# Router logits by token tile, and the experts' register values behind the one-hot rows

### What is the reference?

```python
def moe(u, router_w, router_b, w1, w3, w2):
    s = jax.nn.sigmoid((u @ router_w).astype(jnp.float32))      # (256, 16)
    sb = s + router_b
    group_score = jnp.sum(lax.top_k(grouped(sb), 2)[0], -1)     # 4 groups of 4 experts
    best = jnp.argmax(group_score, -1)
    _, idx = lax.top_k(jnp.where(in_group(best), sb, -jnp.inf), TOP_K)   # TOP_K = 2
    sel = jnp.take_along_axis(s, idx, -1)
    wts = sel / jnp.sum(sel, -1, keepdims=True) * ROUTE_SCALE
    gates = jnp.sum(one_hot(idx) * wts[..., None], -2)
    out = 0
    for e in range(N_EXPERTS):
        out = out + gates[..., e:e + 1] * ((silu(u @ w1[e]) * (u @ w3[e])) @ w2[e])
    return out
```

### What does the change do?

The logits are made tile by tile: those of tile 0 between the second and the third group of tile 1's transposes, those of tile 1 behind the last group. Each part has 16 matmuls with 128 moving columns where there were 16 with 256. On VectorE the operations that make `starts` stand behind the one-hot rows instead of ahead of them, and the signal that SyncE and ScalarE wait for before they load from `starts` is `hot_gates` instead of `onehot`.

```diff
--- before.py
+++ after.py
@@ -591,7 +591,7 @@
             expert(0, 0, True)
             with sp.Fori(1, N_EXPERTS) as e:
                 expert(e, e, False)
-            sp.wait_ge(*step("onehot"))
+            sp.wait_ge(*step("hot_gates"))
             with sp.If(sp.value_load(starts[0:1, ROUNDS * N_EXPERTS:ROUNDS * N_EXPERTS + 1]) > WIN):
                 for r in range(1, ROUNDS):
                     with sp.Fori(r * N_EXPERTS, (r + 1) * N_EXPERTS) as n:
@@ -964,7 +964,7 @@
                 act.wait_ge(sem("hot_t"), s + 1)
                 nc.scalar.activation(hotT[:, 2 * s:2 * s + 2, :], split(bank[6 + s][:, :], 2, LAT), ACT.Copy).then_inc(
                     sem("hot_t_out"), 1)
-            act.wait_ge(*step("onehot"))
+            act.wait_ge(*step("hot_gates"))
 
             def expert(n, first):
                 start = act.value_load(starts[0:1, bass.ds(n, 1)], min_val=0, max_val=PAIRS)
@@ -1461,6 +1461,12 @@
                 V(nc.vector.tensor_tensor(t2, oh, excl, ALU.mult))
                 V(nc.vector.tensor_reduce(pair_at[i], t2, AX.X, ALU.add))
 
+            for tt in range(LT):
+                at_ = [pair_at[i][:, tt:tt + 1] for i in range(2)]
+                V(nc.vector.tensor_scalar(hot[:, tt], iota, at_[0], None, ALU.is_equal))
+                V(nc.vector.scalar_tensor_tensor(hot[:, tt], iota, at_[1], hot[:, tt], ALU.is_equal, ALU.add),
+                  "onehot" if tt else None)
+
             nc.vector.tensor_scalar(late, cnt, float(WIN), None, ALU.is_gt)
             nc.vector.tensor_scalar(mid, off, float(WIN - PAIRS), None, ALU.add)
             V(nc.vector.tensor_scalar(base, base, float(-WIN - PAIRS), None, ALU.add))
@@ -1474,12 +1480,6 @@
             nc.vector.tensor_copy(starts[:, N_EXPERTS:2 * N_EXPERTS], mid[0:1, :])
             nc.vector.tensor_copy(starts[:, 2 * N_EXPERTS:3 * N_EXPERTS], late[0:1, :])
             V(nc.vector.tensor_copy(starts[:, 3 * N_EXPERTS:], most[0:1, :]))
-
-            for tt in range(LT):
-                at_ = [pair_at[i][:, tt:tt + 1] for i in range(2)]
-                V(nc.vector.tensor_scalar(hot[:, tt], iota, at_[0], None, ALU.is_equal))
-                V(nc.vector.scalar_tensor_tensor(hot[:, tt], iota, at_[1], hot[:, tt], ALU.is_equal, ALU.add),
-                  "onehot" if tt else None)
             for tt in range(LT):
                 for i, dst in enumerate((hotg[:, tt], hot2)):
                     V(nc.vector.tensor_scalar(dst, iota, pair_at[i][:, tt:tt + 1], gate[i][:, tt:tt + 1],
@@ -2034,6 +2034,15 @@
                         last = mix_step(wo_pieces[i][1], tt, c, woring[i % 5][:, BANK * c:BANK * (c + 1)])
                     last.then_inc(sem("mix_mm"), 1)
 
+            def router(tt):
+
+                pe.wait_ge(sem("u_t_out"), 4 * tt + 4)
+                for k in range(KT):
+                    last = nc.tensor.matmul(bank[4][0:N_EXPERTS, tt * P:(tt + 1) * P], rwt[:, k, :],
+                                            uT[:, k, tt * P:(tt + 1) * P], start=(k == 0), stop=(k == KT - 1),
+                                            skip_group_check=True)
+                return last
+
             for tt in range(LT):
                 for n in range(4):
                     if n % 2 == 0:
@@ -2044,12 +2053,10 @@
                         last = nc.tensor.transpose(bank[n][:, k * P:(k + 1) * P],
                                                    ub[:, tt, (4 * n + k) * P:(4 * n + k + 1) * P], ident)
                     last.then_inc(sem("u_t"), 1)
-            pe.wait_ge(sem("router_in"), 32)
-            pe.wait_ge(sem("u_t_out"), 8)
-            for k in range(KT):
-                last = nc.tensor.matmul(bank[4][0:N_EXPERTS, 0:LAT], rwt[:, k, :], uT[:, k, :], start=(k == 0),
-                                        stop=(k == KT - 1))
-            last.then_inc(step("logits")[0], 1)
+                    if tt and n == 1:
+                        pe.wait_ge(sem("router_in"), 32)
+                        router(0)
+            router(1).then_inc(step("logits")[0], 1)
             pe.wait_ge(*step("logits_out"))
             for tt in range(LT):
                 last = nc.tensor.transpose(bank[5][:, N_EXPERTS * tt:N_EXPERTS * (tt + 1)],
```

### Where does the old version spend its time?

One profiled execution on the slowest core, in us unless ns is written; L12 is line 12 of the kernel. 1 busy time (PEld: TensorE's weight loads), 2 busy tenths in 40 slices (PEclk: granted clock), 3 DMA queues, 4 the chain that ended last, 5 costly groups with the idle time before them and its releaser, 6 DMA issues.

```text
span 1622.9 us, 47440 instructions
## 1 busy us (share of the span) xinstructions
PE 1528.7 (94%) x21652; PEld 1181.2 (73%) x21652; DVE 612.1 (38%) x951; ACT 247.3 (15%) x516; POOL 114.2 (7%) x180
## 2 busy tenths in 40 slices
PE   5989999999999999999999994999999999999986
PEld 2147445656876488999984442699999999999973
DVE  4755666554029864766622137100100000010015
ACT  2011000000014554212101012200010000001002
POOL 0002222221000011112100000000000000000000
PEclk9989999999999996999969996999999999999988
DMA  9989999997130010000035715099999999999921
GB/s 358 423 304 390 331 341 331 371 352 244 52 130 1 1 58 2 4 4 4 4 120 208 268 40 207 22 373 369 379 400 399 389 392 398 401 380 401 400 110 52
DMA packets 95978, 381.98 MB, mean 235 GB/s; under 512 B 12946, under 2 KB 45969, under 8 KB 66817
## 3 DMA queue, kind: packets, MB, share of 16 engines
q1 hardware_dynamic: 77266, 313.25, 49.4%
q0 software_dynamic: 18432, 67.12, 11.2%
q10 hardware_dynamic: 176, 0.05, 0.0%
HBM read 378.26 MB, written 2.13 MB: 234 GB/s over the span
## 4 chain that ended last, share of the span: by engine, by line
PE 88%; DVE 5%; DMA 4%; issue 2%; ACT 1%; SPq 0%; DVEq 0%; ACTq 0%
PE bank L2099 21%; PE bank L1603 18%; PE bank L1786 11%; PE bank L2130 10%; PE bank L1977 6%; PE bank L1606 3%; DMA arena<-in_mod_w_dram 3%; PE bank L2074 2%; PE bank L2154 2%; PE bank L1572 2%; PE bank L1714 1%; PE bank L1659 1%; PE bank L1679 1%; PE bank L1756 1%; PE bank L1793 1%
## 5 line engine op out<-in xcount | busy, mean ns | idle before, releaser
L2099 PE MATMUL bank<-arena 128*64 128x96 f32 x8192 | 345.0, 245 | 4.2 <-issue 2.1
L2099 PEld LDWEIGHTS bank<-arena 128*64 128x64 f32 x8192 | 342.7, 136 | 4.9 <-issue 4.9
L1603 PE MATMUL bank<-arena 128*128 128x256 f32 (+2 forms) x928 | 298.4, 483 | 1.3 <-ACT arena L726 1.3
L1603 PEld LDWEIGHTS bank<-arena 128*128 128x128 f32 (+1 forms) x928 | 175.6, 189 | 123.3 <-issue 108.9
L1786 PEld LDWEIGHTS bank<-arena 64*64 64x64 f32 x5952 | 202.5, 146 | 21.7 <-issue 11.1
L1786 PE MATMUL bank<-arena 64*64 64x32 f32 (+2 forms) x5952 | 207.8, 231 | 9.9 <-DVE arena L1324 3.7
L1037 DVE SCALAR_TENSOR_TENSOR arena<-arena 128x1024 f32<-128x1024 f32 x128 | 164.1, 1286 | 103.2 <-DMA arena<-in_mod_w_dram 102.7
L1498 DVE TENSOR_TENSOR arena<-arena,bank 128x192 f32<-128x192 f32 x32 | 11.3, 354 | 458.4 <-ACT arena L973 458.4
L2130 PE MATMUL bank<-arena 128*64 128x96 f32 x4096 | 172.3, 246 | 1.1 <-issue 1.1
L2130 PEld LDWEIGHTS bank<-arena 128*64 128x64 f32 x4096 | 170.2, 137 | 1.5 <-issue 1.5
L1977 PE MATMUL bank<-arena 128*128 128x512 f32 x256 | 112.3, 596 | 0.0
(11 more groups left out here) (309 smaller groups left out, 1082.9 us busy)
## 6 DMA issues: line engine op xcount, KB each, us to landing
arena<-in_exp_w_dram SPq DMA_DIRECT2D x192, 1024.0 KB, 6.8
arena<-in_mod_w_dram POOLq DMA_DIRECT2D x128, 512.0 KB, 6.4
arena<-in_mod_w_dram SPq DMA_DIRECT2D x16, 2048.0 KB, 10.2
arena<-in_w_in_dram SPq DMA_DIRECT2D x15, 2048.0 KB, 18.2
arena<-in_w_out_dram SPq DMA_DIRECT2D x12, 768.0 KB, 6.8
arena<-parked_rows SPq DMA_DIRECT2D x1, 4096.0 KB, 15.7
arena<-in_w_out_dram SPq DMA_DIRECT2D x4, 1024.0 KB, 4.9
arena<-in_mla_w_uq_dram SPq DMA_DIRECT2D x1, 3072.0 KB, 10.0
```

The lines of the kernel that those rows point to most:

```text
L1603: last = nc.tensor.matmul(bank[n % 8][0:w, 0:t1 - t0], wring[g % 3][:, k, j:j + w], xT[:, k, t0:t1], start=(k == 0), stop=(k == KT - 1))
L2099: last = nc.tensor.matmul(bank[2 * (f // 2) + w][q, (f % 2) * WIN:(f % 2 + 1) * WIN], ering[(2 * (k // 4) + w) % 6][:, k % 4, f * P:(f + 1 ...
```

### How fast was the old version?

| | before |
|---|---|
| time, median of 3 runs | 1620.97 us (1616.18 to 1625.24) |
| time of the profiled execution | 1624.59 us |
| its span | 1622.9 us |
| mean granted TensorE clock | 0.959 |
| TensorE busy (matmuls) | 1528.7 us, 94% |
| VectorE busy | 612.1 us, 38% |
| ScalarE busy | 247.3 us, 15% |
| chain that ended last | PE 88%, DVE 5%, DMA 4%, issue 2%, ACT 1% |

### Did it help?

About level: a run takes 0.46% less time than it did.

| | before | after |
|---|---|---|
| time, median of 14 runs each | 1620.62 us (1612.72 to 1625.72) | 1613.8 us (1604.06 to 1616.22) |
| ratio, 95% interval | | 0.9954 (0.9934 to 0.9975) |
| time of the profiled execution | 1624.59 us | 1616.01 us |
| its span | 1622.9 us | 1614.3 us |
| mean granted TensorE clock | 0.959 | 0.962 |

The account below looks back on a forecast made before the run. It took the serial chain of waits from the last transposes to the gather of expert rows as the bound: -1.9 us for register values and about +0.4 us for logits sum to -1.5 us, giving 1619.5 us, range 1613 to 1625.5.

Parts of the forecast that it names:

- the wrong sign: Logits between tile 1's transposes and the gather: forecast to end at 996.3 to 998.1 against 996.7, about +0.4 us.
- The register values: VectorE ahead of the first one-hot row: 1.89 us leaves the chain and falls under the 30.02 us gather; -1.9 us.
- the later signal: The two waits that now ask for the later step were to fall under the 30.02 us gather.
- The logits: TensorE's router matmuls: 32 instructions of 256 columns, 9.90 us, become 64 of 128 columns; about +0.4 us.
- its term for the clock: Logits stretch: granted clock at the lower level up to 991.8, so the first 32 narrow instructions cost 213 to 249 ns.
- 6.8 to 8.0: First 32 narrow logits instructions, from 983.4, at the low clock: 6.8 to 8.0 us.
- 2.7: Between the logits' halves: the other two transpose groups and the eviction add 2.7 us.
- its forecast of 3.4 to 4.0 us: Second half of the logits, router(1), at the higher clock: 3.4 to 4.0 us.
- shifted as a whole: Experts behind the change: they shift as a whole, their weight loads too, being asked for as pieces are used.
- a wait for weights: Second expert: TensorE is 33.11 of 36.30 us busy, the idle time taken as waiting for weights.

### Why the time fell by more than was predicted

The prediction was 1619.5 us, 1.5 us less than before, with a range of 1613 to 1625.5 us; 1613.8 us was measured. The range held it and the move stayed within half a per cent, but the gain, 6.8 us, was more than four times the forecast. That the time still fell into the range is owed to the width of the range, which was taken from the spread of the runs, and not to the steps of the prediction. The cause of the measured outcome is three gains of about equal size: 1.9 us of register values that left the chain, which was forecast; 1.2 to 2.3 us of logits, because TensorE's clock rose earlier, which was given the wrong sign; and a stall of 2.4 us in the loading of code far behind the change, which was not seen.

**The register values.** The prediction said that the 1.9 us of VectorE work between the places of the pairs and the first one-hot row leave the chain, and that the later signal costs nothing. This was right. From the last logit to the gather the kernel took 18.61 us before and 16.70 us after; with this part alone 16.68 us, and with the logits' part alone 18.57 us. The gather of 30 us hides the moved work.

**The logits.** The prediction said that splitting them costs 0.4 us, because the first 32 narrow instructions would run at the low clock and only a gap of 0.7 us would be filled. This step failed, in its term for the clock: it took the moment at which the clock had risen in the kernel before, about 992 us, as given. That moment depends on what TensorE did ahead of it. In the kernel before, TensorE stopped for 0.7 us between tile 1's two pairs of transposes and for 0.8 us while the last of them were evicted, and the granted clock rose in the midst of the logits (0.50 from 991 to 992 us, 0.75 from 992 to 993, 1.00 behind that). After, it worked from 980.9 without a gap until the clock rose at 987.0. From there on everything ran twice as fast: the last 8 transposes took 1.1 us instead of 2.0, the second half of the logits 3.68 us, and the 32 instructions of the first half 5.59 us where 6.8 to 8.0 were forecast. Between the two halves 1.77 us passed where 2.7 were forecast; the second half fell into its forecast of 3.4 to 4.0 us.

The three traced kernels with undivided logits and no work put ahead of them brought the last one 19.85, 20.07 and 20.70 us behind the mark (the start of ScalarE's pass over tile 1's squares, shortly ahead of the change), the four with divided logits 18.42 to 18.61 us: the split is worth 1.2 to 2.3 us, by where the clock happens to rise. The moment of the rise goes with the start of TensorE's work without a gap. Counted from the mark, that work began after 5.4 us in three traces with the first half inside the transposes, and the clock rose after 11.4 to 11.5 us; it began after 8.0 us with the first half behind all transposes, and the clock rose after 13.0 us; it began after 10.8 us in the three traces with undivided logits, and the clock rose after 14.8 to 16.5 us. Within the last group the same code differs by 1.7 us, so the size of the gain is partly luck, but the groups do not overlap. The place inside the transposes was worth little in the end: with the first half behind all transposes the last logit came 0.2 us later than in the whole change, as the whole change waits 0.74 us for the last eviction after its clock has risen.

The narrower instructions are not cheaper in themselves. A wide one took 0.43 us at the low clock (14 in 5.99 us, in the kernel before) and 0.21 us at the high one (17 in 3.60 us, in the same kernel), a narrow one 0.21 us at the low clock (19 in 4.00 us) and 0.115 us at the high one (32 in 3.68 us, in the kernel after). So two narrow ones cost about as much as one wide one at either level. The two levels of the granted clock are 0.50 and 1.00: in the kernel after it read 0.50 up to 986 and 1.00 from 987 us on.

The kernel before with TensorE kept busy ahead of the transposes bears on this too: there the clock was high at the transposes and each group of 8 took 1.08 us instead of 1.97. But it fell again in the gaps that followed, the logits still took 8.48 us. There TensorE worked without a gap from 10.0 us behind the mark on and the clock rose after 12.8 us, so the start of that work does not set the moment alone. And no run had the undivided logits at the high clock throughout.

**Code loading.** The prediction followed the change to the start of the experts and took everything behind as shifted as a whole. That step failed too. In the kernel before, TensorE stopped for 2.43 us after three transposes of the output stage (where TensorE turns the experts' rows back, behind the last expert), more than 550 us behind the change. The stop was counted as "issue", a wait for nothing that the profile shows. The DMA view of the stretch from 1563.3 to 1571 us of the kernel before names what came in (in tenths of 40 slices of 0.19 us, then the packets by queue):

```profile
...
DMA  0000000300000000000000004000000000000000
...
q8 instruction: 2, 0.03, 2.0%
...
```

Nothing moved but two packets of the instruction queue, near 1564.7 and 1568.0 us, and TensorE began some 2.7 us behind each, at 1567.43 and 1570.77. Behind the expert loop TensorE branches over the code of further rounds of experts, which this input does not need. The reading that fits, inferred from these packets, is that the target is not loaded yet: three transposes run from what the first packet brought, and the second packet comes while TensorE stands. The kernel after has two packets there as well, near 1559.3 and 1562.5 us, and ran 16 transposes from 1561.84 us on without a stop (3.69 us); by the same reading the first packet brought it enough instructions to work through until the second had come. The change lengthened TensorE's code ahead of the loop by 64 instructions, and by this reading that moved the boundary between the two packets. The runs show the place of the code as the cause: 64 idle instructions added to the kernel before took the stall away (2.9 us less in that stage) with the logits untouched; the register values alone, with TensorE's code as it was, kept it (2.29 us); and 184 idle instructions added to the whole change, 248 in all, brought it back 4 transposes later, that is 8 instructions, and with 1.44 us. 248 and 8 make a distance of 256 instructions between boundaries.

The same boundaries show ahead of that, where TensorE enters the expert loop (the second expert). The chain of the kernel before, with L2099 the first matmuls of an expert:

```profile
...
1080.39 5.97 PE bank L2099 x143
1086.36 0.87 issue
1087.23 5.55 PE bank L2099 x128
1092.78 0.66 issue
1093.44 5.56 PE bank L2099 x127
...
```

The pauses stand 127 or 128 matmuls apart, with their weight loads 254 to 256 instructions. The first one comes after 143 matmuls in the kernel before. With 32 instructions (16 matmuls and their loads) more ahead of the loop it comes after 127, with 64 after 110 or 111 (in all four such kernels), with 248 after 147, which is 4 more than 143 just as in the output stage. A wait for weights would not move with the code. The prediction took the idle time of this expert, 3.2 us, for a wait for weights; it is five such pauses of 0.19 to 0.89 us, and from 1080.3 to 1112 us, with these pauses, the instruction queue brought 5 packets. In its sum that cost nothing, but the loading of code could be seen there before the change was made.

The instruction queue shows the same distance. The first expert of the kernel before has 768 matmuls, with their weight loads 1536 instructions, and from 1048.2 to 1080.4 us the queue brought 6 packets, one for 256 of these instructions. In the second expert, with the same number of instructions, it brought 6 as well (5 up to 1112 us, one up to 1116.7), and none from there to 1560 us. What a load costs differs: nothing in the first expert of the kernel before, where its chain has no pause in 32.1 us, up to 0.89 us in the second, and 2.43 us soon behind the branch. Ahead of the first instruction behind the branch TensorE waited 3.62 us in the kernel before and 3.64 us in the kernel after.

**The sum.** 1.9 us for the register values, 1.2 to 2.3 us for the logits and 2.4 us for the stall make 5.5 to 6.6 us, beside the 6.8 us of the medians. The two profiled executions differ by 8.1 us between the mark and the same pass of the last norm; the rest of that, some 1.5 us in gather, experts and output, was not traced to a cause. Stages with the same code differ by as much between traces: the gather took 32.2 to 33.5 us in the eight kernels.

**What stays open.** In the output stage the kernels without the stall have two lengths, 45.7 and 45.8 us (the whole change, and the kernel before with 64 idle instructions) and 43.2 to 43.3 us (the divided logits alone, the first half behind all transposes, TensorE kept busy ahead of the transposes). The trace puts the difference on the clock, which was up 4 us into the stage with the logits alone, and in the whole change more than 8 us into it. Whether it is chance or belongs to a kernel cannot be told from one trace of each. It may be why the logits' part alone, with 1612.1 us, came out no slower than the whole change with 1613.8 us, though it lacks the 1.9 us of the register values. Only totals with wide intervals stand against each other there.

### What carries over to other kernels?

Where TensorE works in short bursts between waits, count the gaps before the instructions: the same products in narrower pieces, placed so that no gap is left, can bring the high clock earlier. Here that was worth 1.2 to 2.3 us, though the number of instructions had doubled. The place of code counts too: 64 more of TensorE's instructions ahead of a loop and a branch took a stall of 2.4 us out of the output stage, and with 248 more there was one of 1.44 us. So a difference that shows up far behind an edit, as "issue" with packets on the instruction queue, is tested by adding idle instructions to the kernel before, in more than one number, since one number can take a stall away (64 here) and another may bring a worse one (the kernel with 32 more had seven stops of 9.43 to 9.88 us). Do this before a gain or a loss is put down to the edit itself.

### What was not expected of the hardware?

- The kernel before with 32 instructions (16 matmuls and their weight loads) added to keep TensorE busy ahead of the transposes was 5.2% slower, 1704.63 us against 1621.86. TensorE stopped for 9.43 to 9.88 us before every second expert, seven times, with three packets on the instruction queue in the first of these stops, and ran at half clock behind it. The stage of the experts took 602.2 us instead of 515. With 64 and 248 instructions of shift nothing of this was seen (514.15 and 515.24 us). From 1000 to 1600 us the instruction queue brought 66 packets instead of 15. That the shift of the loop by 32 instructions is the reason fits this, but was not tested alone, and why 32 should be bad stays open.
- A boundary of the instruction loads cost 2.43, 2.29 and 1.44 us where it came 3, 3 and 7 transposes behind a branch. In each case TensorE went on 3.2 to 3.3 us after the first instruction at the branch's target.
- The high clock did not outlast two short gaps: with 1.55 and 0.83 us of idle around 1.1 us of work, in the kernel with TensorE kept busy, the granted clock was 0.50 again. In the whole change it outlasted a single gap of 0.74 us: it read 1.00 ahead of it and behind it.
